# Four output projections in three fp32r parts, and the shared expert's products moved ahead of the router

**Trace summary.** How to read it: one execution, slowest core, us unless ns; L and a number is a source line. 1 busy time by engine, 2 the same in 40 slices (tenths; PEclk the granted TensorE clock), 3 DMA queues, 4 the chain that set the end, 5 groups by cost and what they waited for, 6 DMA issues and landing times. The chain is left out here.

```text
span 1403.0 us, 18840 instructions
## 1 busy us (share of the span) xinstructions
PE 1309.1 (93%) x7216; PEld 905.4 (65%) x7216; DVE 685.1 (49%) x1460; ACT 448.1 (32%) x818; POOL 101.5 (7%) x131
## 2 busy tenths in 40 slices
PE   5998989999899989998889989988999999999997
PEld 5888765897559846997557778764444444454444
DVE  5575674565646454645368866653222222222223
ACT  5251642434335144425343436310211111111111
POOL 1221023000510000000012000000000000000000
PEclk9989999999999999999899999999999999999999
DMA  9552553556336534555035440306999999999990
GB/s 344 175 181 94 191 198 120 180 195 244 117 120 231 186 139 139 213 201 113 0 120 201 159 153 15 120 31 264 421 421 421 422 422 422 422 417 405 404 403 32
DMA packets 105298, 317.54 MB, mean 226 GB/s; under 512 B 15633, under 2 KB 21009, under 8 KB 84113
## 3 DMA queue, kind: packets, MB, share of 16 engines
q1 hardware_dynamic: 102208, 312.56, 58.6%
q10 hardware_dynamic: 3026, 4.11, 0.8%
HBM read 315.60 MB, written 1.05 MB: 226 GB/s over the span
## 5 line engine op out<-in xcount | busy, mean ns | idle before, releaser
L1407 ACT ACTIVATE weights_high<-ring 128x2048 fp32r<-128x2048 f32 (+2 forms) x84 | 152.7, 1867 | 207.1 <-PE psum L688 67.9
L1832 DVE TENSOR_TENSOR weights_low<-ring,weights_high 128x2048 fp32r<-128x2048 f32 (+2 forms) x84 | 185.4, 2242 | 30.1 <-ACT weights_high L1407 29.1
L688 PE MATMUL psum<-input_high,weights_high 128*128 128x256 f32 x480 | 138.4, 288 | 4.7 <-DVEq L1871 4.0
L688 PE MATMUL psum<-input_high,weights_low 128*128 128x256 f32 x480 | 137.8, 287 | 0.0
L688 PE MATMUL psum<-input_low,weights_high 128*128 128x256 f32 x480 | 137.8, 287 | 0.0
L700 PE MATMUL psum<-weights_high,input_high 128*128 128x512 f32 (+2 forms) x272 | 103.2, 380 | 4.2 <-issue 4.2
L2703 DVE TENSOR_TENSOR y_low<-psum,y_high 128x512 fp32r<-128x512 f32 x54 | 36.0, 689 | 144.3 <-ACT y_high L1657 144.3
L700 PE MATMUL psum<-weights_low,input_high 128*128 128x512 f32 (+2 forms) x272 | 102.0, 375 | 0.0
L700 PE MATMUL psum<-weights_high,input_low 128*128 128x512 f32 (+2 forms) x272 | 101.8, 374 | 0.0
L1203 PE MATMUL psum<-gate_up0b,V 128*64 128x512 f32 x224 | 101.5, 596 | 0.0
L1203 PE MATMUL psum<-gate_up0a,V 128*64 128x512 f32 x224 | 101.5, 596 | 0.0
(11 more groups left out here) (395 smaller groups left out, 2689.8 us busy)
## 6 DMA issues: line engine op xcount, KB each, us to landing
gate_up0a<-in_exp_gate_up SPq DMA_DIRECT2D x28, 1024.0 KB, 11.7
gate_up0b<-in_exp_gate_up SPq DMA_DIRECT2D x28, 1024.0 KB, 13.7
gate_up1a<-in_exp_gate_up SPq DMA_DIRECT2D x26, 1024.0 KB, 11.0
gate_up1b<-in_exp_gate_up SPq DMA_DIRECT2D x26, 1024.0 KB, 13.0
ring<-in_w_ada SPq DMA_DIRECT2D x12, 2048.0 KB, 8.3
ring<-in_b_w_in SPq DMA_DIRECT2D x8, 2048.0 KB, 8.7
ring<-in_d_w_in SPq DMA_DIRECT2D x8, 2048.0 KB, 8.9
ring<-in_a_w_in SPq DMA_DIRECT2D x7, 2048.0 KB, 9.0
```

The costliest lines, as they stand in the source:

```text
L688: last = nc.tensor.matmul(bank[:, 256 * f:256 * f + 256], w2_[x][:, d, col + 128 * f:col + 128 * f + 128], in2[y][:, d, :], start=(k == 0) ...
L1407: nc.scalar.activation(hi_half(m, k), ring[i][:, x], ACT.Copy).then_inc(s_wh, 1)
L1832: v.tensor_tensor(w_lo[i][:, x], ring[i][:, x], hi_half(m, k), ALU.subtract).then_inc(s_wl, 1)
```

**Timings so far.**

- median of three runs: 1405.17 us (1403.08 to 1410.07)
- the profiled execution: its own time, its span: 1404.75 us, 1403.0 us
- TensorE matmul busy: 1309.1 us (93%)
- VectorE busy: 685.1 us (49%)
- ScalarE busy: 448.1 us (32%)
- mean granted TensorE clock: 0.975 of full

**Computes.**

```python
def first_block(x, ...):
    h = x
    for i in range(4):
        u = rms_norm(h, norm_pre[i])
        y = mixer[i](u, ...)              # each ends in  (o * silu(z)) @ w_out,  256x1024 @ 1024x1024
        h = h + rms_norm(y, norm_post[i])
    return h

def moe_ffn(h, ...):                      # t: 256 tokens of 1024
    scores = sigmoid(t @ w_router)        # 64 experts, top 8 of them by groups
    ...
    routed = ...                          # gate/up/down of each chosen expert, weighted by its gate
    shared = (silu(t @ w_sg) * (t @ w_su)) @ w_sd      # the shared expert, width 256
    return routed + shared
```

**Change tried.** Output projections: the first block of `w_out` is split by ScalarE (`w_high`) and VectorE (`w_low`) in the last units of attention, the second during the projection. The transposed input is taken out of PSUM as a high part by ScalarE (`high_in`) and a low part by VectorE (`low_in`). TensorE then runs `end_P`. High parts go to `w_hi[1]` and over QK in the first two layers, over QK and over bias in the other two; the scratch of the squares moves from QK to V.

Router: the shared expert's accumulators (`shared`) and the tables' (`table`) get bank pairs by which pair the router left free; the shared products run in pieces around the second tile, its activations are brought forward on VectorE, and ScalarE copies the transposed activations.

```diff
             def project_out(src):
-                w = [slot()[:, :].rearrange("p (c n) -> p c n", n=512) for _ in range(2)]
                 for t in range(T):
                     pe.wait_ge(s_u, c.up("u"))
                     one_tile(src, t)
+                w = []
                 for t in range(T):
                     pe.wait_ge(s_uT, c.up("uT"))
                     a, b = acc("d")
-                    last = mm_R(a[:, :], w[0], t, 0, 512)
                     if t == 0:
-                        mm_R(b[:, :], w[1], t, 0, 512).then_inc(acc_done, 1)
+                        w.append(end_block(512))
+                    last = end_P(a[:, :], w[0], t, 0, DC, 0, t == 0)
+                    if t == 0:
+                        w.append(end_block(512))
+                        end_P(b[:, :], w[1], t, 0, DC, 0, True).then_inc(acc_done, 1)
                         continue
                     last.then_inc(s_oa, 1)
...
+                    end_P(b[:, :], w[1], t, 0, DC, 0, False, first_tile).then_inc(acc_done, 1)
...
             def next_layer(layer):                      # ScalarE
+                for t in range(T):
+                    high_in(t)
+                w_high()
                 act.wait_ge(o_done, c.o)
                 w_high()
-                c.tr += 4
...
+            def high_out_A(n):                          # layers B and C alike, at (5, 6) and h >= 2
+                if n in (13, 14):
+                    w_high(1, [n - 13])
-            attention(UA, CAUSAL, load_mod, 3)
+            attention(UA, CAUSAL, load_mod, 3, high_out_A)
...
             for q in range(4):                          # the fourth layer
                 stick_exp(q)
                 stick_log(q)
+                if q == 3:
+                    act.wait_ge(s_sc, 8)
+                    w_high()
...
             def project_out(i, combine=None):           # VectorE
...
-                for t in range(T):
-                    tile_in(uT, t)
+                low_in(0)
+                if i < 3:
+                    w_low([1])
+                w_low([0])
+                low_in(1)
+                w_low([1])
                 w_low()
...
+            def low_out_A(n):                           # B at 6, C after two heads
+                if n == 14:
+                    w_low([0])
...
             for q in range(4):
+                if q == 3:
+                    w_low()
                 for i in range(2 * q, 2 * q + 2):
                     stick_in(i)
...
+            pe.wait_ge(*prev["acc", 1 - acc_router % 2])      # TensorE, after the router of tile 0
+            pe.wait_ge(s_sh_gu, 16)
+            shared_gate_up(0, range(4))
+            next_tile(u, 1)
+            shared_gate_up(0, range(4, 6))
             pe.wait_ge(s_uT, c.up("uT"))
             mm_R(b[:, 0:64], wr, 1, 0, 64).then_inc(acc_done, 1)
             for i in range(2):
                 pe.wait_ge(*prev["tr", i])
             token_rows(1)
-            pe.wait_ge(*prev["acc", 0])
+            shared_gate_up(0, range(6, 8))
+            shared_gate_up(1, range(6))
+            pe.wait_ge(*prev["acc", acc_router % 2])
...
-            pe.wait_ge(s_sh_gu, 16)
-            shared_gate_up(0, range(DC))
-            pe.wait_ge(*prev["acc", 1])
             pe.wait_ge(s_r1, 1)
...
-            shared_gate_up(1, range(DC // 2))
+            shared_gate_up(1, range(6, DC))
             pe.wait_ge(s_r2, 1)
...
-            shared_gate_up(1, range(DC // 2, DC))
+            shared_act_T(0)
             pe.wait_ge(s_r2, 2)
...
+            shared_act_T(1)
```

More of the change, by code:

```diff
@@ L142, in build @@
             w_hi = [sb(f"weights_high{i}", P, SLOT, dt=f32r, stack=projections) for i in range(2)]
+            biash_ = sb("high_over_bias", P, 16 * 256, dt=f32r, stack=projections)
         sb("over_uT", P, DC * S)
@@ L455, in with_mods @@
             return stream
+        OUTS = []
         def closing(w_out):
             a, b = outw(w_out)
+            OUTS.append((a, b))
             return [(a, 0, HALF), (b, 2, 0)]
@@ L489, in build @@
         ON_ACT = [acc_E + k for k in (4, 5, 6, 7, 10, 11, 12)] + [acc_M + k for k in range(4)] + [acc_router]
+        table = banks[2 * (acc_router % 2):2 * (acc_router % 2) + 2]
+        shared = banks[2 - 2 * (acc_router % 2):4 - 2 * (acc_router % 2)]
         def out_by_act(fill):
@@ L502, in build @@
                 loaded[at % RING] += 16 * len(loads)
-                if any(loads is x for x in LA + LB + LC + LD + LE + LE_PROJ + LE_OUT):
+                if any(loads is x for x in LA + LB + LC + LD + LE + LE_PROJ + LE_OUT + [y for x in OUTS for y in x]):
                     SPLITS.append((at % RING, loaded[at % RING], fills, loads[0][1]))
                 at += 1
-        N_IN = len(LA + LB + LC + LD + LE)
+        OUT_AT = [sum(len(x) for x in (LA, LB, LC, LD)[:i + 1]) + 2 * i for i in range(4)]
+        N_IN = len(LA + LB + LC + LD + LE) + 8
         def hi_half(m, k):
+            for i, at in enumerate(OUT_AT):
+                if m - at in (0, 1):
+                    x = ((w_hi[1], QKh_), (QKh_, biash_))[i // 2][m - at]
+                    return x[:, 2048 * k:2048 * k + 2048]
             if m < N_IN:
@@ L520, in hi_after @@
         def hi_after(m, k):
+            for i, at in enumerate(OUT_AT):
+                if m == at:
+                    return SPLITS[m - 1][2] if i < 2 else acc_out[i]
+                if m == at + 1:
+                    return acc_out[i] if i < 2 else None
+                if m == at + 2:
+                    return None
+                if m == at + 3:
+                    return acc_out[i] + 2
             if m < N_IN:
@@ L525, in hi_after @@
             return [SPLITS[m - 2 + k][2], None, SPLITS[N_IN][2], SPLITS[N_IN][2]][m - N_IN]
-        FIRST = [sum(len(x) for x in (LA, LB, LC, LD)[:i]) for i in range(5)]
         GAINS = [lambda k, i=i: (pc("pre", i * DC + k), None) for i in range(4)] + [lambda k: (gs[:, k:k + 1], modc[:, k:k + 1])]
@@ L891, in joint_attention, with end_block, end_P @@
                 head_values(CAUSAL, dict(v=(768, 256)), 3, 256, ready[3])
+            def end_block(n):
+                i = c.w % RING
+                slot()
+                m = c.up("split")
+                return m - 1, 2 * m, w_lo[i][:, :].rearrange("p (c n) -> p c n", n=n)
+            def end_P(out_, block, t, lhs, kc, col, wait, midway=None):
+                m, lows, lo = block
+                for d in range(kc):
+                    if midway is not None and d == kc // 2:
+                        midway()
+                    if wait and d % (kc // 2) == 0:
+                        pe.wait_ge(s_wl, lows - (d == 0))
+                    hi = hi_half(m, d // (kc // 2)).rearrange("p (c n) -> p c n", c=kc // 2)[:, d % (kc // 2), col:col + 512]
+                    for x, y in PARTS:
+                        last = nc.tensor.matmul(out_, in2[x][:, lhs + d, 128 * t:128 * t + 128], (hi, lo[:, d, col:col + 512])[y],
+                                                start=(d == 0 and x + y == 0), stop=(d == kc - 1 and x == 1))
+                return last
             def project_out(src):
-                w = [slot()[:, :].rearrange("p (c n) -> p c n", n=512) for _ in range(2)]
                 for t in range(T):
@@ L901, in project_out, with first_tile @@
                     a, b = acc("d")
-                    last = mm_R(a[:, :], w[0], t, 0, 512)
                     if t == 0:
-                        mm_R(b[:, :], w[1], t, 0, 512).then_inc(acc_done, 1)
+                        w.append(end_block(512))
[3 more added lines that the diff above has]
+                        end_P(b[:, :], w[1], t, 0, DC, 0, True).then_inc(acc_done, 1)
                         continue
                     last.then_inc(s_oa, 1)
[L907 to L913, removed]
+                    def first_tile():
+                        pe.wait_ge(s_u, c.up("u"))
+                        one_tile(u, 0)
+                    end_P(b[:, :], w[1], t, 0, DC, 0, False, first_tile).then_inc(acc_done, 1)
             def columns():
@@ L1105, in _ @@
             attention(UN + UM, FULL, 64, ("RR", 512, "d", lambda: transposes(MK, MH[4:8])), (4,))
[L1106 to L1126, removed]
             def next_tile(src, t):
@@ L1163, in token_rows, with shared_gate_up @@
                     last.then_inc(s_ub, 1)
+            def shared_gate_up(t, chunks):
+                for d in chunks:
+                    last = nc.tensor.matmul(shared[t][:, :], uT[:, d, 128 * t:128 * t + 128], shg[:, d, :],
+                                            start=(d == 0), stop=(d == DC - 1))
+                if d == DC - 1:
+                    last.then_inc(s_sg, 1)
             a, b = acc("a")
@@ L1240, in _, with shared_act_T @@
             ORDER = [(t, n, y) for t in range(T) for n in range(2) for y in range(2)]
-            pe.wait_ge(s_sh_gu, 16)
-            shared_gate_up(0, range(DC))
-            pe.wait_ge(*prev["acc", 1])
+            def shared_act_T(t):
```

(85 more changed lines are left out.)

17 lines of the change are left out of this document (2 added, 15 removed).

**Forecast.** TensorE was taken to set the pace in both changed places. Projections win 22 us less about 12, so 10, and the router 5: 1405 us becomes 1390 us, range 1382 to 1400 us.

**Effect.** Run time went down by 1.2%.

The changed kernel took 1391.35 us (median of four runs, 1390.61 to 1391.95), the kernel before 1405.1 us in the runs beside it (1403.08 to 1410.07). The medians differ by 13.8 us, 1.0%. The ratio on record, which is not simply that of the two medians, is 0.9884 (1.2% less time), with a 95% interval of 0.985 to 0.9918; the 1.0% lies in it too. The prediction was 1390 us, 1382 to 1400.

A forecast was written before the change was run, and what follows sets the result against it.

The forecast's parts named there:

- The raw gain of 22 us in the projections: Output projections on TensorE: 96 three-part products in about 22 us replace 64 fp32 instructions in 27.5 us, 5.5 us per layer.
- The price of 12 us: Weight splits on ScalarE and VectorE: 1 to 3 us a layer in attention, 0.5 to 1 us possible in the projection.
- The router, 5 us: Router stage: shared expert's products run while TensorE waits for the second tile and masks, leaving VectorE's table chain; 5 us won.
- The doubt about the experts' first weights: After the router: its 5 us hold only if these weights, asked for about 2 us earlier, still arrive in time.
- The other side: Attention chains: all 8 moved half splits extend them, 33 us, outweighing the gains; 1411 us, chance of slower 0.04.
- The sum of 15 us: Whole kernel: 10 us net from the projections and 5 us from the router, taking 1405 to 1390 us.

**Why the time came out as predicted, and where the prediction was off.**

**The main cause.** The time fell by 13.8 us because both parts of the change work in the stage they act on. The four layers' closings, from the first transposes of the output projection to the next layer's first product, shrank from 129.8 to 121.3 us, as three products 0.23 us apart replaced two fp32 instructions 0.43 us apart. The router's stage shrank from 46.2 to 39.3 us, as the shared expert's products moved into TensorE's waits. With the projections' part alone the ratio was 0.9911 (0.988 to 0.9941), with the router's part alone 0.9943 (0.9916 to 0.9971). Splitting weights within attention took back 1.3 us in every profile with the new projections (0.4 us in the first layer, 0.9 us ahead of the second closing; less in the two runs with GpSimd's roots earlier), and one wait for the experts' first weights 0.7 us.

**The raw gain of 22 us in the projections, 5.5 us a layer: right as a rate, mostly not kept.** A layer's products are 5 to 6 us shorter where TensorE runs at full clock, but the closings gave only 8.5 us of it.

**The price of 12 us, with the larger part on the attention chains at 1 to 3 us a layer, most in the fourth: the step that failed.** The stretches ahead of the four closings grew by 0.4, 0.9, 0.1 and 1.0 us, and the last of these, the fourth layer's, was not a growth in four other runs with the same instructions there (146.2 to 148.1 us, 148.8 us before the change). The loss was inside the closings, 13.5 of the 22 us, where the prediction had allowed 0.5 to 1 us a layer: in a wait for GpSimd, which it did not follow, and in products at the lower clock, as it took all of them at the full one.

- *GpSimd's roots.* The prediction followed the splits on ScalarE and VectorE and left GpSimd out. In the first layer GpSimd makes 16 bias products for the next layer while VectorE subtracts to get low halves of weights, each from two SBUF blocks. Before, two of the 16 were slowed beside such a subtraction (2.34 and 2.58 us); now five are (2.34 to 2.69 us). GpSimd's 16 products took 23.7 us instead of 18.5 us, the root that the next layer's first tile needs (two steps of under 1 us together) waited behind them, and TensorE waited 2.66 us and then ran at the lower clock. Two products show it, in GpSimd's timeline of the changed kernel at the time of two subtractions, and after them:

```profile
218.39 2.34 POOL L1740 TENSOR_SCALAR bias<-shape_consts 128x256 f32<-128x256 f32 x1
...
224.73 0.85 POOL L1740 TENSOR_SCALAR bias<-shape_consts 128x256 f32<-128x256 f32 x1
```

  VectorE's timeline there:

```profile
215.32 2.29 DVE L1878 TENSOR_TENSOR weights_low<-ring,high_over_QK 128x2048 fp32r<-128x2048 f32 x1 [0.18 <-ACT weights_high L1436]
217.53 4.89 DVE L1878 TENSOR_TENSOR weights_low<-ring,weights_high 128x2048 fp32r<-128x2048 f32 x2
```

  A bias product lasts 2.34 us beside subtractions of 2.3 us each and 0.85 us when VectorE is idle. It also lasted 0.85 us, at 206.77 us, beside VectorE's step for the low part of the input, which reads one of its two blocks from PSUM. With the roots taken up between the bias products, and nothing else altered, the wait vanished and the first layer's closing fell from 32.7 to 28.8 us. The Trainium skill, in "GPSIMD Engine Reference", section "Specifications", says that GpSimd shares its SBUF interfaces with VectorE and that VectorE instructions with two SBUF inputs contend with it; the two rows agree with it.

- *TensorE's clock.* The granted clock of the four closings fell from 0.95, 0.91, 1.00 and 1.00 to 0.84, 0.87, 0.94 and 0.94. In the first layer the first 7 products were 0.43 us apart, at 1.2 GHz, before they came 0.23 us apart. A slow start is not new in the first two layers: the idle times ahead of the first layer's transposes were 2.15 and 0.62 us before and are 1.96 and 0.65 us now, and with the router's part alone, where the projections are the old ones, the first two closings were granted 0.90 and 0.88. New are the slow products behind the wait for GpSimd's root, and slow first products in the third and fourth layers. There the second tile's transposes now wait for a low part from VectorE, 1.07 and 1.13 us where it was 0.44 us; that this wait alone brings the lower clock is not shown, as in other runs the same waits were followed by products at full clock. Filling the waits with spare products, whose results nothing reads, removed the slow start and won nothing in the first two layers, since the late roots took it back (4.29 us of waiting instead of 2.66 in the first, 1.74 instead of 0.29 in the second). With the spare products and the earlier roots together, the roots in the second layer too, the four closings took 112.0 us, 9.3 us less, and the kernel 1380.9 us beside 1390.73 us for the change. The two mends can't be added from single runs: the spare products are worth something only after the roots come earlier. The Trainium skill, in "TensorE: Matmul & The Clock Gate", section "What's actually happening", says that the number of slow matmuls at a start varies from run to run of one kernel; the two profiles of the change, with 7 and 6 slow products in the first layer, agree.

**The router, 5 us: right in kind, a little low.** The stage won 6.9 us, and 5.3 to 6.9 us over all runs with this part. The sum counted the shared expert's products between the masks and the tables and the 3.4 us wait for the shared activations; it left out that the router of the second tile, 3.68 us behind an idle time of 2.35 us before, takes 2.00 us when TensorE has been at work ahead of it. The doubt about the experts' first weights was worth 0.7 us in this profile and nothing in three other runs with this part.

**The other side, slower at 1411 us if every moved split extended the attention chains, by 33 us: refuted.** They grew by 2.4 us at most.

**The sum of 15 us held in part by offsets, and so in part by luck.** The projections gave 6.1 us net (8.5 less 2.4) and not 10, the router 6.9 and not 5. Between the two profiles another 1.6 us belong to neither part: the stretch up to the first layer's last attention units ran 1.2 us longer, and the fifth layer, whose products are the same, ran 2.8 us shorter (200.9 us against 203.7) with the granted clock at 0.99 instead of 0.97. With the same products, that layer took 206.5 to 208.6 us in four other runs, at 0.94 to 0.96, but 200.9 us again when the change was run once more and 201.1 us with both mends, at 0.99. So these 2.8 us are not won by the products; whether the change moves the place where the clock falls is not shown.

What stays open: how much of the 0.9 us that the third and fourth layers each won with both mends is the waits' and how much is where the clock happens to fall, as both also came without an edit there; and how far the 8.5 us of the closings are the change's, as the old projections took 129.8 us in one profile and 132.4 us in another.

**What to carry to other kernels.**

When work moves to idle engines, follow every engine that shares the stage, GpSimd too: what it had to spare before may be what the next tile now waits for. Put the short steps that release the next tile (here two roots of under 1 us) ahead of bulk work in a queue, not behind it. And read a gain stage by stage in the trace, with the granted clock beside it; a stage where TensorE becomes faster but has to wait more gives part of it back, and undoing one of two losses on a chain can show nothing, as the spare products did here until the roots came earlier.

**What the runs showed of the hardware.**

- A GpSimd product on 128 x 256 fp32 lasts 0.85 us, and 2.34 to 2.95 us when it starts during VectorE's subtraction of two SBUF blocks of 128 x 2048 (2.29 us), over all runs here. VectorE loses little: a subtraction that meets such a product took 2.29 to 2.50 us (mean of all subtractions: 2.24 us before, 2.25 us after).
- The granted clock also varies over a long stretch in which TensorE is busy 168 of 178 us: over this stretch of the fifth layer it was 0.94 to 0.99 in profiles of kernels with the same products there.
